# Masking the exponentials of a windowed attention: POOL's affine select in place of VectorE's minima with a table

## The diff under test

The two masks of a prompt tile leave VectorE and its tables leave the constants. POOL does them in place with `affine_select`, which keeps an element where an affine expression of partition and free index is at least 0 and writes 0 elsewhere. POOL's order in a prompt unit changes with it: the first select stands ahead of `group_rstd`, the second behind it, and `affine_bias` moves from the front to behind `decay_keys`. The sample unit keeps VectorE's minima.

```diff
-    c["lims"] = _bf(np.concatenate([lim(mcur), lim(mprev), lim(mnew), lim(mcache)], axis=1))
+    c["lims"] = _bf(np.concatenate([lim(mnew), lim(mcache)], axis=1))
...
         def attend(u, n):
-            e.wait_ge(v_Ec, prompts(u))
+            e.wait_ge(p_Ec, prompts(u))
             if n > 0:
-                e.wait_ge(v_Ep, with_prev(u))
+                e.wait_ge(p_Ep, with_prev(u))
...
-        def limit_prompt(kind):
-            k = 0 if kind == "c" else 1
-            limit(Eb[:, k, :].rearrange("p (g q) -> p g q", g=8), lims[:, k * 128:(k + 1) * 128].unsqueeze(1), [P, 8, 128],
-                  v_Ec if kind == "c" else v_Ep)
...
                 silu_gates(u)
-                e.wait_ge(a_Ec, prompts(u))
-                limit_prompt("c")
                 e.wait_ge(t_dS, prompts(u))
...
                     rotate_sin(u + 1)
-                if n > 0:
-                    e.wait_ge(a_Ep, with_prev(u))
-                    limit_prompt("p")
...
+        def select_current(u):
+            view = Eb[:, 0, :].rearrange("p (g q) -> p g q", g=8)
+            e.wait_ge(a_Ec, prompts(u))
+            e.affine_select(out=view, in_=view, pattern=[[0, 8], [1, 128]], base=0, channel_multiplier=-1,
+                            compare_op=ALU.is_ge, fill=0.0).then_inc(p_Ec, 1)
+
+        def select_previous(u):
+            view = Eb[:, 1, :].rearrange("p (g q) -> p g q", g=8)
+            e.wait_ge(a_Ep, with_prev(u))
+            e.affine_select(out=view, in_=view, pattern=[[0, 8], [-1, 128]], base=0, channel_multiplier=1,
+                            compare_op=ALU.is_ge, fill=0.0).then_inc(p_Ep, 1)
...
             elif live:
-                if u >= 2:
-                    e.wait_ge(v_Ec, prompts(u))
-                    affine_bias(u - 2)
+                select_current(u)
                 group_rstd(u)
+                if UNITS[u][1] > 0:
+                    select_previous(u)
                 if nxt:
                     rotate_add(u + 1)
                     decay_keys(u + 1)
+                if u >= 2:
+                    affine_bias(u - 2)
                 if u > 0:
                     row_rstd(u - 1)
```

More of the change, by code:

```diff
@@ L68, in make_consts @@
     lim = lambda m: np.where(m, big, 0.0)
-    mcur = (j[:, None] <= j[None, :])
-    mprev = (j[:, None] >= j[None, :])
     mnew = (sj[:, None] == sj[None, :]) & (jj[:, None] <= jj[None, :])
     mcache = (j[:, None] >= np.arange(8)[None, :])
-    c["lims"] = _bf(np.concatenate([lim(mcur), lim(mprev), lim(mnew), lim(mcache)], axis=1))
+    c["lims"] = _bf(np.concatenate([lim(mnew), lim(mcache)], axis=1))
     return c
@@ L109, in build_program @@
     d_smalls = din("smalls", [128, 24])
-    d_lims = din("lims", [128, 392], BF16)
+    d_lims = din("lims", [128, 136], BF16)
     yp = dout("yp", [NB, NT * 128, D])
@@ L156, in build_program @@
     maskR = sb("maskR_s", [P, 2, 512], F32)
-    lims = sb("lims_s", [P, 392], BF16)
+    lims = sb("lims_s", [P, 136], BF16)
     identb = sb("identb_s", [P, 128], BF16)
@@ L289, in build_program @@
         "a_En a_Ecc a_Sbs a_oT a_uT")
-    (v_scT, v_cond, v_g18, v_gnwf, v_wo, v_hTs, v_P, v_gy, v_lnr, v_Ec, v_Ep, v_S, v_vpe, v_rot, v_gc, v_mixA, v_vpl,
+    (v_scT, v_cond, v_g18, v_gnwf, v_wo, v_hTs, v_P, v_gy, v_lnr, v_S, v_vpe, v_rot, v_gc, v_mixA, v_vpl,
      v_sg, v_lnc, v_En, v_Ecc, v_Snw, v_last, v_step) = sems(
-        "v_scT v_cond v_g18 v_gnwf v_wo v_hTs v_P v_gy v_lnr v_Ec v_Ep v_S v_vpe v_rot v_gc v_mixA v_vpl "
+        "v_scT v_cond v_g18 v_gnwf v_wo v_hTs v_P v_gy v_lnr v_S v_vpe v_rot v_gc v_mixA v_vpl "
         "v_sg v_lnc v_En v_Ecc v_Snw v_last v_step")
-    p_ones, p_qk, p_ks, p_rstd, p_rsl, p_vm4, p_yout = sems("p_ones p_qk p_ks p_rstd p_rsl p_vm4 p_yout")
+    p_ones, p_qk, p_ks, p_Ec, p_Ep, p_rstd, p_rsl, p_vm4, p_yout = sems("p_ones p_qk p_ks p_Ec p_Ep p_rstd p_rsl p_vm4 p_yout")
     def pe_program(e):
@@ L970, in dve_program @@
                 e.wait_ge(a_En, 1)
-                limit(Eb[:, 0, :].rearrange("p (g q) -> p g q", g=8), lims[:, 256:384].unsqueeze(1), [P, 8, 128], v_En)
+                limit(Eb[:, 0, :].rearrange("p (g q) -> p g q", g=8), lims[:, 0:128].unsqueeze(1), [P, 8, 128], v_En)
                 rotate_cos(u + 1)
@@ L983, in dve_program @@
                         e.wait_ge(a_Ecc, 1)
-                        limit(Eb[:, 1, :].rearrange("p (g j) -> p g j", j=8), lims[:, 384:392].unsqueeze(1), [P, 128, 8], v_Ecc)
+                        limit(Eb[:, 1, :].rearrange("p (g j) -> p g j", j=8), lims[:, 128:136].unsqueeze(1), [P, 128, 8], v_Ecc)
                     if it == 4:
```

## The program it belongs to

```python
h = x * (1.0 + scale[:, None, :]) + shift[:, None, :]
z = h @ w_in          # D_MODEL 1024 -> 3328: q_a, k_a, v_a, g_a, q_r, k_r, v_r, g_r
# group A: window of 128, 8 query heads on 2 kv heads of 64, with learned sinks
s = jnp.einsum('bnqhgd,bnkhd->bnhgqk', q, k).astype(jnp.float32) * (HEAD_DIM_A ** -0.5)
rel = qpos[:, :, None] - kpos[:, None, :]
valid = (rel >= 0) & (rel <= WINDOW) & (kpos[:, None, :] >= 0)
s = jnp.where(valid[None, :, None, None], s, -1e30)
m = jnp.maximum(s.max(-1, keepdims=True), sink)
p = jnp.exp(s - m)
p = p / (p.sum(-1, keepdims=True) + jnp.exp(sink - m))
o_a = jnp.einsum('bnhgqk,bnkhd->bnqhgd', p.astype(v.dtype), v)
# group B: retention over chunks of 128, 4 heads of 128, rotary q and k
s = jnp.einsum('bihd,bjhd->bhij', qf, kf) * dmat[None]
o_r = jnp.einsum('bhij,bjhe->bihe', s, vf) + inter
S_new = jnp.exp(log_gamma * L)[None, :, None, None] * Sf + jnp.einsum(
    'bjhd,bjhe->bhde', kf * k_decay[None, :, :, None], vf)
# back
mixed = jnp.concatenate([o_a * silu(g_a), groupnorm(o_r) * gn_w * silu(g_r)], axis=-1)
r = DEEPNORM_ALPHA * x + gate[:, None, :] * (mixed @ w_out)
out = layernorm(r) * ln_w + ln_b
```

## Baseline

| | |
|---|---|
| median of 3 runs | 782.95 us (776.75 to 803.48) |
| profiled execution | 776.74 us, span 775.2 us on its slowest core |
| TensorE matmul busy | 628.7 us (81%) |
| VectorE busy | 546.9 us (71%) |
| ScalarE busy | 328.7 us (42%) |
| POOL busy | 286.9 us (37%) |
| chain that ended last | PE 48%, DMA 14%, DVE 13%, POOL 2% |

### Its profile

The page is one execution under the profiler, slowest core; times in us unless marked ns, Lnnn a source line. Parts: engine busy times, 40 slices in busy tenths (PEclk is TensorE's granted clock), DMA queues, the critical chain, the costliest instruction groups (busy, mean ns, idle before and its releaser), DMA issues.

```text
span 775.2 us, 13734 instructions; the slowest of 8 cores (768.0 to 775.2 us)
## 1 busy us (share of the span) xinstructions
PE 628.7 (81%) x4180; PEld 311.6 (40%) x4180; DVE 546.9 (71%) x1376; ACT 328.7 (42%) x525; POOL 286.9 (37%) x188
## 2 busy tenths in 40 slices
PE   0165574499899999998998989599999999998962
PEld 0021331244444544454444444254444544454431
DVE  0001452478788898889888548588788898888887
ACT  0040224135544654453356344446544654454431
POOL 3001011054344454444456015244354444444442
PEclk9998798699999999999999779799999999999987
DMA  8999998569663332234525658773172223323231
GB/s 154 188 179 172 195 268 97 66 186 187 98 214 75 76 104 76 78 103 130 184 79 176 197 172 167 91 195 95 47 206 77 84 78 76 76 83 95 69 90 55
DMA packets 67091, 97.60 MB, mean 126 GB/s; under 512 B 43689, under 2 KB 49065, under 8 KB 64443
## 3 DMA queue, kind: packets, MB, share of 16 engines
q1 hardware_dynamic: 60219, 81.52, 41.0%
q0 software_dynamic: 6800, 15.21, 13.0%
HBM read 79.54 MB, written 24.38 MB: 134 GB/s over the span
## 4 chain that ended last, share of the span: by engine, by line
PE 48%; DMA 14%; DVE 13%; another core or an unknown queue 9%; issue 7%; SPq 2%; POOL 2%; ACT 2%; DVEq 1%; POOLq 0%; ACTq 0%
PE ps L308 26%; PE ps L344 9%; PE ps L325 6%; DMA gbc<-g 5%; DMA xt<-wout 3%; POOL qkr L1023 2%; DMA mixT<-mixed 2%; PE ps L332 2%; DVE rA L762 1%; PE ps L370 1%; DMA srs<-xT_s 1%; DVE Sst L937 1%; DVE rc L799 1%; DMA tabt<-tabs 1%
## 5 line engine op out<-in xcount | busy, mean ns | idle before, releaser
L344 PE MATMUL ps<-wog,mixT 128*128 128x512 bf16 x528 | 123.8, 389 | 10.4 <-DVE g L951 6.7
L1023 POOL TENSOR_TENSOR qkr<-rA,rB 128x1024 bf16<-128x1024 f32 x33 | 83.1, 2520 | 105.4 <-DVE rB L770 105.4
L1010 POOL TENSOR_TENSOR scr<-scr,smalls_s 128x1 f32<-128x1 f32 x33 | 45.6, 1382 | 179.4 <-DVE scr L829 177.2
L1004 POOL TENSOR_TENSOR ot<-ot,lnb_bc 128x1024 f32<-128x1024 f32 x32 | 75.6, 2361 | 92.4 <-ACT ot L654 61.9
L308 PE MATMUL ps<-wsb_ga,hT 128*128 128x512 bf16 x264 | 71.0, 418 | 25.0 <-DVE ot L809 22.4
L640 ACT ACTIVATE tg<-ps 128x1024 f32<-128x1024 f32 x33 | 33.8, 1024 | 117.9 <-PE ps L308 117.9
L344 PEld LDWEIGHTS ps<-wog,mixT 128*128 128x128 bf16 x528 | 52.2, 100 | 75.6 <-issue 16.8
L809 DVE TENSOR_TENSOR ot<-ps,gbc 128x1024 f32<-128x1024 f32 x32 | 39.2, 1224 | 56.2 <-DMA gbc<-g 30.0
L325 PE MATMUL ps<-hT,wsb_q 128*128 128x512 bf16 x256 | 64.4, 399 | 7.4 <-ACT hT L595 6.6
L308 PE MATMUL ps<-wsb_vr,hT 128*128 128x512 bf16 x264 | 66.1, 395 | 4.6 <-DMA wsb_vr<-w_vr 4.6
L308 PE MATMUL ps<-wsb_gr,hT 128*128 128x512 bf16 x264 | 64.5, 388 | 4.0 <-DMA wsb_gr<-w_gr 4.0
(11 more groups left out here) (141 smaller groups left out, 1102.9 us busy)
## 6 DMA issues: line engine op xcount, KB each, us to landing
xT_s<-xT SPq DMA_DIRECT2D x8, 2048.0 KB, 10.8
xt<-xp SPq DMA_DIRECT2D x32, 512.0 KB, 4.7
yp<-ot SPq DMA_DIRECT2D x31, 512.0 KB, 2.7
tabt<-tabs SPq DMA_DIRECT2D x33, 128.0 KB, 4.4
wog<-wada POOLq DMA_DIRECT2D x2, 1024.0 KB, 18.5
sld<-wada POOLq DMA_DIRECT2D x2, 1024.0 KB, 44.6
cch<-wada POOLq DMA_DIRECT2D x2, 1024.0 KB, 51.3
sld<-srT SPq DMA_DIRECT2D x8, 256.0 KB, 4.8
```

The costliest lines, as they stand in the source:

```text
L344: ins = e.matmul(bank(2 + nh), mixT[:, kc, :], wog[:, kc, nh * 512:(nh + 1) * 512], start=kc == 0, stop=kc == 7)
L1004: e.tensor_tensor(o, o, lnb_bc[:], ALU.add).then_inc(p_yout, 1)
L1010: e.tensor_tensor(rsl, vpl, smalls[:, 16:17], ALU.pow).then_inc(p_rsl, 1)
L1023: e.tensor_tensor(qkr[:].rearrange("p h d -> p (h d)"), rA[:], rB[:], ALU.add).then_inc(p_qk, 1)
```

## Expected

TensorE was taken to bound the prompt units; 6.6 us from rotate-add waits and perhaps 2 us before the attend matmuls made about 8 us less, so 780 minus 8 gave 772 us, range 762 to 792.

## Timing with the edit

The kernel now needs 0.95% more time.

The change made the kernel slower. Over 20 executions each the median went from 779.94 to 793.11 us; both medians hold executions in which one die ran at a lower clock, and with those left out the ratio to the kernel before is 1.0095, with a 95% interval of 1.0059 to 1.0131, so about 7 us are lost against the kernel before. The profiled execution has a span of 782.2 us on its slowest core against 775.2 us, at the same granted TensorE clock (0.942 against 0.943).

The account below looks back on a forecast made before the run.

Parts of the forecast that it names:

- The step that failed: POOL's bias add in prompt units moves behind the key decay, where POOL was idle and nothing needs it soon; no cost given.
- the gain of the masks: Two minima of about 0.68 us leave VectorE in each unit; the rotation ends about 0.7 us earlier; about 8 us less.
- the first term: TensorE's wait for POOL's rotate add, before the query and key transposes: 0.6 us less in 11 units, 6.6 us.
- the second: TensorE's wait for the second minimum before the attend matmuls: perhaps 2 of 6.5 us less, the second exponential being masked earlier.
- A select of 1024 bf16 columns: POOL's masking operation, two in each prompt unit: about 2.1 us each, scaled from the key decay; break-even near 2.7 us.
- The rival in the prediction: POOL's selects cost about 4 us each, pushing the rotate add later, about 805 us; slower by over 2% had chance 0.14.

## Looking back

### Why the prediction was wrong

The forecast was 772 us, about 8 us less than the kernel before. The median went from 779.94 to 793.11 us instead, and the ratio 1.0095 (1.0059 to 1.0131) means about 7 us more than the kernel before.

- **The main cause.** The diff also moved POOL's bias add from the front of the unit to behind the key decay. There it runs at the same time as VectorE's residual, the sum of the scaled input and the gated tile. Both read two fp32 tiles of 1024 columns from SBUF (they work on different buffers, so no data ties them), and one of them is held until the other has ended, nearly always the residual, which begins second: 216 of 256 residuals began inside a bias add and ended 1.07 to 1.18 us behind it. The residual grew from 1218 to 1972 ns in the mean (24 us of VectorE's time), VectorE reached the next unit late, and TensorE's wait for the retention weights, VectorE's first product of a unit, grew from 3.8 to 17.9 us. The move alone, with the masks left on VectorE, made the kernel slower by 2.8% (2.4 to 3.3%). The change with only the bias add put back to the front of the unit, ahead of POOL's power for the group norm, made it faster, 0.9931 (0.9901 to 0.9961) of the kernel before.
- **The step that failed** is the half sentence that the bias add "moves behind the key decay, where POOL was idle and nothing needs it soon". It put the move at nothing. POOL was idle there, and no engine needs the result soon, though the store waits for it in SyncE's queue; but neither was the question. The sum held POOL's new place against POOL's own idle time and against who waits for the result. It did not hold it against what VectorE does at that moment. The rows to see it by were in the trace before: in one unit the key decay runs from 630.45 to 631.49 us and the residual from 631.67 to 632.89 us, so a bias add of 2.35 us put behind the key decay lies on top of the residual (its row stands below). What the runs showed in place of nothing is 754 ns more for each residual in the mean (1218 to 1972 ns), and 1.65% of the kernel's time for the place of the bias add.

```profile
631.67 1.22 DVE L815 SCALAR_TENSOR_TENSOR ot<-xt,ot 128x1024 f32<-128x1024 f32 x1
```

- **The rule behind it.** The Trainium skill has it on the page "SBUF — State Buffer", section "Who interferes with whom": a VectorE instruction with two SBUF inputs contends with a GpSimd instruction that reads SBUF, the ports they share are an exclusive lock, and the order of issue decides which of the two blocks. The traces agree on the lock: the held residuals ended 1.07 us or more after the bias add, the statistics with one SBUF input kept 1.29 us beside it, and in one pair whose starts lie 0.06 us apart it was the bias add that grew, to 3.49 us. The order of issue itself is not in the traces, only the starts: where the bias add began 0.04 to 0.06 us ahead, the residual went free 24 times and was held 7 times, and with 0.07 us or more it was always held.
- **What was right: the gain of the masks.** Without VectorE's minima the rotation was forecast to end 0.7 us earlier; in a unit without a projection chunk it ends 7.7 us behind the start of the retention weights instead of 8.35 us (medians over the cores). The waits were forecast to shrink by 6.6 us (TensorE for the rotate add) and 2 us (the attend matmuls for the mask). In the changed kernel they shrank by 16.6 - 11.5 = 5.1 us and 6.5 - 1.4 = 5.1 us. The kernel with the masks on POOL and the bias add early gained 0.7% or 5.4 us of the 8 forecast. Its wait for the rotate add is 11.9 to 13.5 us by core (16.6 to 18.3 us before), for the mask 3.1 to 4.7 us (6.2 to 6.5 us before), but for the retention weights 6.4 to 7.1 us, against 3.0 to 3.8 us before, which takes part of the gain back. So the first term was somewhat too large and the second about right, and the growth of the last wait was in no term.
- **What was mis-sized.** A select of 1024 bf16 columns was put at 2.1 us, from a product of two inputs and 512 columns in 1.04 us; it takes 1.1 us. That product has two inputs and the select one; no run separates this from the other differences between the two. The Trainium skill, "GPSIMD Engine Reference", section "Engine selection", says that operations of two inputs are about twice as slow there as on VectorE, and that those of one input run roughly at line rate. The rows agree as far as they go: 1.1 us for one input against 2.1 us by the rate of the product. The error did no harm: in the changed kernel the rotate add still waits for VectorE's rotation, not for the select. (The end of the exponential was also read as 624.2 us where its row gives 624.02 us, which changes nothing.)
- **The rival in the prediction**, that the selects would be slow (4 us) and push the rotate add back, was not it: the selects took 1.1 us and the wait for the rotate add shrank. Its sum was also off in itself: 1.7 us in 11 units and 0.9 us in the 20 or so others make about 37 us, not the 25 us that stand between 780 and 805 us. The kernel came out slower by a cause that was in neither branch.
- **Why the loss shows only in some units.** Where an extra projection (a chunk) fills TensorE, its own work covers VectorE's delay in part or in full: near the end of the second prompt the unit with one chunk went from 18.2 to 18.6 us with the change, the one with two from 19.0 to 18.5 us. In the last three units, which have no chunk, a unit took 17.1 us before, 18.1 us with the change, 16.8 us with the bias add ahead and 18.5 us with the move alone (medians over the cores).
- **A second, smaller path.** SyncE's queue holds the store of a tile ahead of the transpose of the next mixed tile, and the store waits for the bias add. When the bias add was made to wait for the residual, the kernel became slower still, 1.0138 (1.0106 to 1.0170), with a wait of 6.2 us for one transpose and 12.7 us behind the reload of the gate row (9.5 us in the changed kernel, 7.2 us before); with the store issued last it came to 1.0061 (1.0040 to 1.0083). In the changed kernel itself this path is not proven: moving the store there gave 1.0072 (1.0044 to 1.0100) against 1.0095 (1.0059 to 1.0131). The slowest core's wait for a transpose of 4.6 us may be part of it, but a wait of 4.4 us stands on the slowest core of the faster kernel with the bias add ahead too.

### What to carry to other kernels

When an operation moves on POOL, lay its new interval over VectorE's timeline, not only over POOL's idle time: in these traces two operations that read two SBUF tiles each on the two engines ran one after the other, and the one that began later paid the overlap, all but some 0.14 us of it (2.93 us for a residual of 1.22 us that began 1.85 us before the end of the bias add). A sign to look for is an instruction that the diff does not touch and whose mean duration has grown: it counts as busy, so no list of waits shows it. Read a diff for what it reorders besides what it is named for; here the named part gained 0.7% and the reordering then lost 1.65%. A late producer also holds everything that is queued in order behind its store.

### What the runs showed of the hardware

- `affine_select` on POOL: 1.09 to 1.11 us in the mean for 128x1024 bf16 in place, with the pattern over 8 heads of 128 queries; the first in a unit and the second cost nearly the same. One select on each core took 1.70 us.
- Held or free, by operands, under the same bias add: the residual with two SBUF inputs stood still; the row centring, also with two, went from 1276 to 1669 ns in the mean when the bias add met it; the statistics, with one, stayed at 685 ns each. With the masks on POOL and the bias add at the front of the unit, even a sum of 128x4 elements took 0.75 us at 605.93 us, beside a bias add that ended at 606.66 us, and 0.16 us where it came after one. So the early place is not free of the hold either.
- Without VectorE's second minimum (two bf16 inputs from SBUF), which used to run into the start of POOL's rotate add, the rotate add fell from 2520 to 2353 ns in the mean. With the minima kept and only the bias add moved it stayed at 2524 ns. This fits the same hold, seen from POOL's side.
- Who is held when both begin at once: where the bias add began 0.04 to 0.06 us ahead, the residual went free in 24 cases, with a bias add of about 3.5 us, and was held in 7, with a residual of 3.36 us; with 0.07 us or more between them it was always held.
